# Trainium2: two transformer blocks on one core; no barrier behind the experts, the next layer's first pieces prepared later, the final norm with tokens on partitions

## The chip, the cores and the metric

The kernel runs on one core of one Trainium2 chip. The metric is the device time of one execution in microseconds (us), the median of the runs shown. The core has TensorE (PE, matrix products and transposes into the eight PSUM banks `ps`), VectorE (DVE), ScalarE (ACT), GpSimd (POOL) and SyncE (SP, which only issues transfers here). The engines run their own instruction lists and meet through semaphores.

## The reference

One block (four kinds of token mixing and a feed-forward part) is followed by two layers of a second block, for 256 tokens of width 1024 (and 256 context tokens that leave after the first of the two layers). The change touches how a layer of the second block ends, and the last norm:

```
        h2 = modulate(rmsnorm(x, g_norm2[i]), sh2, sc2)
        x = x + gt2 * ec_moe(h2, w_router[i], w_e1[i], w_e3[i], w_e2[i])
...
    return rmsnorm(x, g_final)

def ec_moe(h, w_r, w1, w3, w2):
...
    hid = jax.nn.silu(jnp.einsum('becd,edf->becf', xin, w1)) * jnp.einsum('becd,edf->becf', xin, w3)
    ye = jnp.einsum('becf,efd->becd', hid, w2) * gate[..., None].astype(h.dtype)
    return jax.vmap(lambda yb, ib: jnp.zeros((n, D), h.dtype).at[ib.reshape(-1)].add(yb.reshape(-1, D)))(ye, idx)

def rmsnorm(x, g):
    xf = x.astype(jnp.float32)
    y = xf * lax.rsqrt(jnp.mean(xf * xf, axis=-1, keepdims=True) + EPS)
    return y.astype(x.dtype) * g
```

Sixteen experts each take 32 of the 256 tokens of a stream and return 32 rows of 1024; these rows are scaled and added back at their tokens.

## The kernel before

Activations lie with features on partitions: `XT` holds 8 chunks `c` of 128 features, with 256 tokens (layer 1, the last one, `n = T`) or 512 (layer 0, with the context, `n = 2 * T`) along the row. All is float32. The instruction lists of the engines are written out by hand in the order of the program, each engine with a cursor that counts pieces of weights, PSUM banks and barriers. `barrier` is: each of PE, ACT, DVE and POOL finishes what it has, raises `stage_done`, and waits for the other three.

Weights outside the experts come as a stream of 1 MB transfers from SP's queue into a `ring` of 6 places. A piece (half a transfer) is taken apart before PE uses it: ACT copies it to `piece_hi` in a rounded format (`split_hi`, L492) and DVE or POOL writes the rest to `ring_lo` (`split_lo`, L501, L503). Three pieces are kept ahead; `split_ahead` does this for the first three pieces of the next layer, and in the kernel before it stands right at the end of the experts on ACT and on DVE, ahead of the barrier. The expert weights come as 2 MB blocks, into the ring and other places. The transfers for the next layer's ring are issued when the last blocks in the ring have been used.

For each expert PE makes two products with the weights (L2499), ACT and DVE form the hidden rows, PE turns them (L2552) and makes the third product. `save_expert` copies the result to `YE` (DVE L2568, ACT L2577). The rows of four experts are one group: PE places them at their tokens with `GT` (L2513) and DVE adds them to `XT`, scaled by `MOD` (L2522). The last group is left for `scatter_pe` (L620) and `scatter_dve` (L2636), behind the barrier.

Then comes the norm of the next stage. ACT squares each chunk of `XT` (`square_act`, L1028), POOL adds the squares of chunks 1 to 4 to those of chunk 0 (`squares_pool`, L1034), PE sums over the partitions with a product with ones (`norm_sums_pe`, L1053). Behind one more barrier DVE and ACT make the reciprocal root (L1117, L1089, L1121), PE spreads it over the partitions (L1067), ACT copies it out (L1095), and DVE multiplies `XT` by the gain and by it (L1103). ACT loads its table for the root ahead of that barrier (`table`, L1022). In layer 0 DVE also makes `gmod` for the next layer (L2033, L2034), ahead of the barrier. At the end of the program there is one more barrier, PE turns the normed chunks so that tokens lie on partitions (L618), ACT copies the four banks to `OUT` (L2654) and, behind a last barrier, issues one transfer of 1 MB to `out` (L2945).

Of the kernel before, what the change touches and what calls it, by code (L numbers as in the profile page):

```python
# [297 lines left out]
def build(nc, a, out):  # L298
    ctx = ExitStack()
    with ctx:  # L300
# [74 lines left out]
        stored = sem("stored")  # L375
        act_step = sem("act_step")
# [2194 lines left out]
        def experts_act(act, cur, st, layer):  # L2571
# [22 lines left out]
            split_ahead(act, cur)  # L2594

        def experts_dve(dve, cur, st, layer):
# [26 lines left out]
            split_ahead(dve, cur)  # L2623
# [7 lines left out]
        def scatter_dve(dve, cur, st, layer):  # L2631
            for c in range(DC):
                def op(bank, c=c):
                    for s in range(st):
                        tok = slice(s * T, (s + 1) * T)
                        ins = nc.vector.scalar_tensor_tensor(XT[:, c, tok], bank[:, tok], MOD[:, layer * MODC + 5 * DC + c, s:s + 1],  # L2636
                                                             XT[:, c, tok], ALU.mult, ALU.add)
                    return ins
                read_bank(dve, cur, True, op)
            cur.add("back", 24)  # L2640


        OUT = wk(8192, TT, D)

        def turn_out_pe(pe, cur):
            for m in range(TT):
                for h in range(2):
                    bank_parts(pe, cur, [(P, c * P, P, [(HF[:, 4 * h + c, m * P:(m + 1) * P], ident)])
                                         for c in range(4)], turn=True)

        def turn_out_act(act, cur):
            for m in range(TT):
                for h in range(2):
                    read_bank(act, cur, True, lambda bank, m=m, h=h: nc.scalar.activation(  # L2654
                        OUT[:, m, h * 512:(h + 1) * 512], bank, ACT.Copy))

# [8 lines left out]
        OUT_DONE = [17, 25]  # L2665
# [3 lines left out]
        def _(sp):  # L2669
# [75 lines left out]
            blocks(1)  # L2745


        @block.tensor
        def _(pe):
# [47 lines left out]
            for layer in range(LAYERS):  # L2797
# [44 lines left out]
        def _(act):  # L2842
# [55 lines left out]
            for layer in range(LAYERS):  # L2898
# [35 lines left out]
                barrier(act, cur)  # L2934
                for c in range(DC):
                    skip_banks(cur, 1)
                    square_act(act, cur, SQ_BACK, n, c, cur.g - 1)
                table(steps, ACT.Sqrt)
                barrier(act, cur)
            main_norm_act(act, cur, steps, T, split=False)  # L2940
            barrier(act, cur)
            turn_out_act(act, cur)
            barrier(act, cur)
            ended.append((cur.stage, cur.p, cur.g))
            act.dma_start(out.rearrange("a (m p) d -> p (a m) d", p=P), OUT).then_inc(stored, 16)  # L2945
            act.wait_ge(stored, 16)
# [3 lines left out]
        def _(dve):  # L2950
# [45 lines left out]
            for layer in range(LAYERS):  # L2996
# [37 lines left out]
                barrier(dve, cur)  # L3034
                scatter_dve(dve, cur, n // T, layer)
                if layer + 1 < LAYERS:
                    dve.wait_ge(loads, 16 * LOADS["par"][layer + 1])
                    gmod_dve(dve, steps, "g1", 6 * (layer + 1) + 1)
                barrier(dve, cur)
            main_norm_dve(dve, cur, steps, T, lambda c, s: p2("g_final", c), split=False)  # L3040
            barrier(dve, cur)
            skip_banks(cur, 4)
            barrier(dve, cur)
# [5 lines left out]
        def _(pool):  # L3049
# [32 lines left out]
            for layer in range(LAYERS):  # L3082
# [30 lines left out]
                barrier(pool, cur)  # L3113
                squares_pool(pool, cur, steps, SQ_BACK, n)
                barrier(pool, cur)
            barrier(pool, cur)
            barrier(pool, cur)
# [205 lines left out]
```

## Time and profile before

| | |
|---|---|
| median of 3 runs | 2837.45 us (2834.03 to 2837.53) |
| the profiled execution's own time | 2834.02 us |
| its span, first to last instruction | 2832.2 us |
| PE busy | 2541.3 us (90%) |
| DVE busy | 1045.9 us (37%) |
| ACT busy | 882.3 us (31%) |
| POOL busy | 426.8 us (15%) |
| mean granted TensorE clock | 0.980 of full |

The page is read so: the busy share says that PE bounds the whole, but the change touches two short places in which all engines take turns. For these the list of instructions in order of time is the view to read: each row has the start, the time to the end of the last of its instructions, the engine, the line, what is written and read, the count, and in brackets how long the engine had been idle and for whom. A name with a q (DVEq, ACTq) is the engine's queue: what is shown for L479 is the drain in `barrier`.

### The profile page before, as it was taken

How to read it: one execution, taken by the hardware profiler on the slowest of the kernel's cores; microseconds unless marked ns; L12 is line 12 of the kernel's file. 1: busy time of each engine (PE TensorE's matmuls, PEld its weight loads, DVE VectorE, ACT ScalarE, POOL GpSimd, SP SyncE). 2: the span in 40 equal slices, each digit the busy share in tenths (PEclk: the TensorE clock that was granted, in tenths of full speed). 3: DMA queues.
4: the chain of work that ended last, by engine and by line, in shares of the span. 5: the costliest groups of instructions: out<-in, count | busy, mean ns of one | idle time of the engine just before them, and what ended most of it. 6: DMA issues, size and time to landing. Idle time of an engine off the chain costs nothing. (4 is left out here: it accounts for less than half of the span.)

```text
span 2832.2 us, 36664 instructions
## 1 busy us (share of the span) xinstructions
PE 2541.3 (90%) x15228; PEld 1808.8 (64%) x15228; DVE 1045.9 (37%) x1526; ACT 882.3 (31%) x1395; POOL 426.8 (15%) x217
## 2 busy tenths in 40 slices
PE   7999989999999999899998788887998998887877
PEld 7888878899998778688852222224776983222223
DVE  4548632336764534444440011114455652000001
ACT  4465543344443343422231000002334441000001
POOL 0430017680000231000310000000132011000000
PEclk9999999999999999899999999999999999999998
DMA  5434327764543221322279999996212449999995
GB/s 215 164 135 163 107 73 298 298 231 170 180 165 134 75 71 45 149 104 90 102 316 427 428 427 428 427 428 253 104 60 86 164 179 373 428 428 428 428 427 247
DMA packets 66573, 669.50 MB, mean 236 GB/s; under 512 B 7264, under 2 KB 8432, under 8 KB 10736
## 3 DMA queue, kind: packets, MB, share of 16 engines
q1 hardware_dynamic: 63936, 654.62, 58.2%
q0 software_dynamic: 2208, 11.56, 1.2%
q8 instruction: 121, 1.98, 0.3%
q10 hardware_dynamic: 272, 1.05, 0.1%
q14 instruction: 36, 0.29, 0.0%
HBM read 666.13 MB, written 1.06 MB: 236 GB/s over the span
## 5 line engine op out<-in xcount | busy, mean ns | idle before, releaser
L593 PE MATMUL ps<-A,piece_hi 128*128 128x256 f32 (+1 forms) x1952 | 617.1, 316 | 20.6 <-ACTq L479 7.2
L594 PE MATMUL ps<-A,piece_hi 128*128 128x256 f32 (+1 forms) x1952 | 604.8, 310 | 0.0
L595 PE MATMUL ps<-A,ring_lo 128*128 128x256 f32 (+1 forms) x1952 | 604.4, 310 | 0.0
L492 ACT ACTIVATE piece_hi<-ring 128x1024 fp32r<-128x1024 f32 x378 | 393.3, 1054 | 210.5 <-DVEq L631 104.8
L2499 PE MATMUL ps<-ring,WK 128*64 128x512 f32 x1680 | 381.6, 598 | 81.2 <-DMA ring<-in_blocks 63.3
L593 PEld LDWEIGHTS ps<-A,piece_hi 128*128 128x128 f32 x1952 | 376.7, 193 | 59.9 <-issue 24.8
L503 POOL TENSOR_TENSOR ring_lo<-ring,piece_hi 128x1024 fp32r<-128x1024 f32 x123 | 312.4, 2551 | 680.1 <-ACT piece_hi L492 623.8
L501 DVE TENSOR_TENSOR ring_lo<-ring,piece_hi 128x1024 fp32r<-128x1024 f32 x255 | 317.3, 1249 | 255.1 <-ACT piece_hi L492 254.6
L595 PEld LDWEIGHTS ps<-A,ring_lo 128*128 128x128 f32 x1952 | 377.1, 193 | 18.1
L594 PEld LDWEIGHTS ps<-A,piece_hi 128*128 128x128 f32 x1952 | 377.2, 193 | 17.7
L2499 PEld LDWEIGHTS ps<-ring,WK 128*64 128x64 f32 x1680 | 113.0, 136 | 328.5 <-issue 193.9
L2617 DVE TENSOR_TENSOR WK<-WK,ps 128x512 f32<-128x512 f32 x32 | 22.0, 687 | 562.5 <-PE ps L2499 562.5
L1034 POOL TENSOR_TENSOR WK<-WK 128x512 f32<-128x512 f32 (+1 forms) x36 | 40.3, 1118 | 1050.2 <-ACT WK L1028 1049.5
L593 PE MATMUL ps<-WKR,piece_hi 128*128 128x256 f32 (+1 forms) x624 | 188.1, 302 | 1.0 <-DVE WKR L713 1.0
L594 PE MATMUL ps<-WKR,piece_hi 128*128 128x256 f32 (+1 forms) x624 | 186.7, 299 | 0.0
L595 PE MATMUL ps<-WKR,ring_lo 128*128 128x256 f32 (+1 forms) x624 | 186.7, 299 | 0.0
L2585 ACT ACTIVATE WK<-ps 128x512 f32<-128x512 f32 x32 | 19.1, 597 | 510.6 <-PE ps L2499 510.6
L593 PE MATMUL ps<-piece_hi,A 128*128 128x256 f32 (+1 forms) x480 | 156.9, 327 | 2.5 <-DVE WK L2107 2.3
L594 PE MATMUL ps<-ring_lo,A 128*128 128x256 f32 (+1 forms) x480 | 153.6, 320 | 0.0
L595 PE MATMUL ps<-piece_hi,A 128*128 128x256 f32 (+1 forms) x480 | 153.6, 320 | 0.0
L2499 PE MATMUL ps<-WK 128*64 128x512 f32 x576 | 131.0, 596 | 16.3 <-DMA WK<-in_blocks 13.5
L2499 PE MATMUL ps<-hi_place,WK 128*64 128x512 f32 x560 | 127.5, 597 | 16.2 <-DMA hi_place<-in_blocks 13.8
(277 smaller groups left out, 2991.5 us busy)
## 6 DMA issues: line engine op xcount, KB each, us to landing
ring<-in_stream SPq DMA_DIRECT2D x237, 1024.0 KB, 5.0
ring<-in_blocks SPq DMA_DIRECT2D x104, 2048.0 KB, 20.7
WK<-in_blocks SPq DMA_DIRECT2D x36, 2048.0 KB, 20.7
hi_place<-in_blocks SPq DMA_DIRECT2D x34, 2048.0 KB, 20.7
A_place<-in_blocks SPq DMA_DIRECT2D x15, 2048.0 KB, 25.6
WK<-in_na_bias POOLq DMA_DIRECT2D x2, 2048.0 KB, 7.9
WK<-cum_scratch POOLq DMA_DIRECT2D x1, 2048.0 KB, 11.0
ring<-in_blocks SPq DMA_DIRECT2D x2, 1024.0 KB, 18.7
```

Source lines behind the costliest of these rows:

```text
L492: nc.scalar.activation(piece_hi[:, no % 4, :], ring[:, slot, at:at + PIECE], ACT.Copy).then_inc(hi_done[no % 4], 1)
L501: nc.vector.tensor_tensor(to, of, hi, ALU.subtract).then_inc(lo_done[no % 4], 1)
L503: nc.gpsimd.tensor_tensor(to, of, hi, ALU.subtract).then_inc(lo_done[no % 4], 1)
L593: nc.tensor.matmul(out_, l[0], r[0], start=first, stop=False)
L594: nc.tensor.matmul(out_, l[0], r[1], start=False, stop=False)
L595: return nc.tensor.matmul(out_, l[1], r[0], start=False, stop=last)
L1034: ins = nc.gpsimd.tensor_tensor(sq[:, 0, 0:n], sq[:, 0, 0:n], sq[:, c, 0:n], ALU.add)
L2499: last = nc.tensor.matmul(ps[64 * n:64 * n + 64, bank, :].rearrange("p (a t) -> p a t", a=2), lhs, block_half(pe, layer, b, k % 4, n), sta ...
L2585: nc.scalar.activation(SG, ps[:, 2 * (e % 2), :], ACT.Silu).then_inc(moe_silu, 1)
L2617: nc.vector.tensor_tensor(HID[:, e % 2, :], SG, ps[:, 2 * (e % 2) + 1, :], ALU.mult).then_inc(moe_hid, 1)
```

## The change

1. The barrier behind the experts is gone in both layers. In its place `scatter_pe` waits for the saved rows (`moe_saved`) and, from chunk 2 on, for DVE's adds of the group before (`moe_added`), and `scatter_dve` waits for `moe_added`.
2. In layer 0 `split_ahead` stands behind the squares on ACT, and behind the adds on DVE, where it stood ahead of the barrier.
3. The end of layer 1 has no barriers. DVE multiplies each chunk of `XT` by the final gain right behind its add (`gain_dve`); PE turns the gained chunks 0 to 3, sums the squares, turns chunks 4 to 7; the reciprocal root, now one number for each partition, is applied while the banks are read: ACT reads the two banks of the first 128 tokens, DVE the two of the others. `norm_spread_pe` and its copy are not made. SP issues two transfers of 512 KB, one for each half of the tokens.

```
         def scatter_pe(pe, cur, st):
+            pe.wait_ge(moe_saved[0], cur.base("moe"))
+            pe.wait_ge(moe_saved[1], cur.base("moe"))
             for c in range(DC):
+                if c == 2:
+                    pe.wait_ge(moe_added, cur.base("back") + 24)
                 bank_parts(pe, cur, [(P, s * T, T, [(YE[:, s, 1, c * P:(c + 1) * P], GT[:, s, 3, :])])
                                      for s in range(st)])
...
+        GAINED = wk(4096, DC, T)
+        def turn_out_pe(pe, cur, h):
+            pe.wait_ge(gained, 4 * (h + 1))
             for m in range(TT):
+                bank_parts(pe, cur, [(P, c * P, P, [(GAINED[:, 4 * h + c, m * P:(m + 1) * P], ident)])
+                                     for c in range(4)], turn=True)
+        def gain_dve(dve, c, g, cur):
+            dve.wait_ge(bank_free[cur.bank(g)], cur.bank_use(1, g))
+            nc.vector.tensor_scalar(GAINED[:, c, :], XT[:, c, 0:T], p2("g_final", c), None, ALU.mult).then_inc(gained, 1)
+        def final_dve(dve, cur):
+            g0 = cur.g
+            def behind(c):
+                if c > 0:
+                    gain_dve(dve, c - 1, g0 + c - 1, cur)
+            scatter_dve(dve, cur, 1, LAYERS - 1, behind)
+            gain_dve(dve, DC - 1, cur.g - 1, cur)
...
+            nc.vector.tensor_scalar(nvar[:, 0:TT], ps[:, b, 0:2 * TT].rearrange("p (m t) -> p m t", t=2)[:, :, 0],
+                                    1.0 / D, EPS, ALU.mult, ALU.add).then_inc(bank_free[b], 1)
+            dve.wait_ge(norm_sd, cur.base("sd") + 1)
+            nc.vector.reciprocal(nvar[:, 0:TT], nvar[:, 0:TT]).then_inc(rstd_ready, 1)
+            dve.wait_ge(rstd_ready, NORMS)
+            for h, at in enumerate((g + 1, g + 4)):
+                dve.wait_ge(bank_full[cur.bank(at)], cur.bank_use(1, at))
+                nc.vector.tensor_scalar(OUT[:, 1, h * 512:(h + 1) * 512], ps[:, cur.bank(at), :], nvar[:, 1:2], None,
+                                        ALU.mult).then_inc(rows_dve, 1)
+        def final_act(act, cur, steps):
+            for c in range(DC):
+                skip_banks(cur, 1)
+                square_act(act, cur, SQ_BACK, T, c, cur.g - 1)
+            table(steps, ACT.Sqrt)
...
+            for h, at in enumerate((g, g + 3)):
+                act.wait_ge(bank_full[cur.bank(at)], cur.bank_use(1, at))
+                nc.scalar.activation(OUT[:, 0, h * 512:(h + 1) * 512], ps[:, cur.bank(at), :], ACT.Copy,
+                                     scale=nvar[:, 0:1]).then_inc(rows_act, 1)
...
+            sp.wait_ge(rows_act, 2)
+            sp.dma_start(rows[:, 0, :], OUT[:, 0, :]).then_inc(stored, 16)
+            sp.wait_ge(rows_dve, 2)
+            sp.dma_start(rows[:, 1, :], OUT[:, 1, :]).then_inc(stored, 16)
...
                 experts_pe(pe, cur, n // T, layer)
-                barrier(pe, cur)
                 scatter_pe(pe, cur, n // T)
-                norm_sums_pe(pe, cur, SQ_BACK, n)
-                barrier(pe, cur)
-            norm_spread_pe(pe, cur, T)
-            barrier(pe, cur)
-            turn_out_pe(pe, cur)
-            barrier(pe, cur)
+                if layer == LAYERS - 1:
+                    turn_out_pe(pe, cur, 0)
+                    norm_sums_pe(pe, cur, SQ_BACK, n)
+                    turn_out_pe(pe, cur, 1)
+                else:
+                    norm_sums_pe(pe, cur, SQ_BACK, n)
+                    barrier(pe, cur)
...
+                    for c in range(DC):
+                        skip_banks(cur, 1)
+                        square_act(act, cur, SQ_BACK, n, c, cur.g - 1)
+                    split_ahead(act, cur)
+                    table(steps, ACT.Sqrt)
+                    barrier(act, cur)
```

The order of ACT's instructions at the end of layer 0, from the copy of the hidden rows of the last expert on. Before:

```order
L2591 ACTIVATE WK<-ps 128x512 [waits moe_y,moe_turned]
L2577 ACTIVATE WK<-ps 32x512 [waits moe_y]
L2577 ACTIVATE WK<-ps 32x512
L492 ACTIVATE piece_hi<-ring 128x1024 [waits piece_used2,landed1]
L492 ACTIVATE piece_hi<-ring 128x1024 [waits piece_used3,landed1]
L492 ACTIVATE piece_hi<-ring 128x1024 [waits piece_used0,landed2]
L1028 ACTIVATE WK<-XT 128x512 [waits bank_free0,stage_done]
```

The same place of the changed kernel, to the table load; a line number there is 3 higher for the same line (L495 is L492, L1031 is L1028).

```order
L2580 ACTIVATE WK<-ps 32x512 [waits moe_y]
L2580 ACTIVATE WK<-ps 32x512
L1031 ACTIVATE WK<-XT 128x512 [waits bank_free0]
...
L1031 ACTIVATE WK<-XT 128x512 [waits bank_free7]
L495 ACTIVATE piece_hi<-ring 128x1024 [waits piece_used2,landed1]
L495 ACTIVATE piece_hi<-ring 128x1024 [waits piece_used3,landed1]
L495 ACTIVATE piece_hi<-ring 128x1024 [waits piece_used0,landed2]
L1025 ACT_TABLE_LOAD
```

The three first halves moved behind the eight squares, and the first square waits for its bank instead of the barrier. DVE at the same place of the changed kernel, from its last adds (L2642, before L2636) to the first instruction behind the barrier:

```order
L2642 SCALAR_TENSOR_TENSOR XT<-ps,MOD,XT 128x256 [waits bank_full7]
L2642 SCALAR_TENSOR_TENSOR XT<-ps,MOD,XT 128x256
L504 TENSOR_TENSOR ring_lo<-ring,piece_hi 128x1024 [waits hi_done2]
L504 TENSOR_TENSOR ring_lo<-ring,piece_hi 128x1024 [waits hi_done3]
L504 TENSOR_TENSOR ring_lo<-ring,piece_hi 128x1024 [waits hi_done0]
L2036 TENSOR_SCALAR gmod<-MOD 128x16 [waits loads]
L2037 TENSOR_TENSOR gmod<-gmod,par 128x16 [waits dve_step]
L1120 TENSOR_SCALAR nvar<-ps 128x4 [waits dve_step,bank_full0,stage_done]
```

The three second halves (L504) stood ahead of the adds and now stand between the last add and `gmod`. DVE at the end of the program, from the last group's adds on. Before:

```order
L2636 SCALAR_TENSOR_TENSOR XT<-ps,MOD,XT 128x256 [waits bank_full6]
L2636 SCALAR_TENSOR_TENSOR XT<-ps,MOD,XT 128x256 [waits bank_full7]
L1117 TENSOR_SCALAR nvar<-ps 128x2 [waits bank_full0,stage_done]
L1121 RECIPROCAL nvar<-nvar 128x2 [waits norm_sd]
L1103 SCALAR_TENSOR_TENSOR WK<-XT,par,WK 128x256 [waits bank_free1]
L1103 SCALAR_TENSOR_TENSOR WK<-XT,par,WK 128x256 x7
```

The same place now:

```order
L2642 SCALAR_TENSOR_TENSOR XT<-ps,MOD,XT 128x256 [waits bank_full5]
L2662 TENSOR_SCALAR WK<-XT,par 128x256 [waits bank_free4]
L2642 SCALAR_TENSOR_TENSOR XT<-ps,MOD,XT 128x256 [waits bank_full6]
L2662 TENSOR_SCALAR WK<-XT,par 128x256 [waits bank_free5]
L2642 SCALAR_TENSOR_TENSOR XT<-ps,MOD,XT 128x256 [waits bank_full7]
L2662 TENSOR_SCALAR WK<-XT,par 128x256 [waits bank_free6]
L2662 TENSOR_SCALAR WK<-XT,par 128x256 [waits bank_free7]
L2676 TENSOR_SCALAR nvar<-ps 128x2 [waits bank_full2]
L2679 RECIPROCAL nvar<-nvar 128x2 [waits norm_sd]
L2683 TENSOR_SCALAR WK<-ps,nvar 128x512 [waits bank_full1,rstd_ready]
L2683 TENSOR_SCALAR WK<-ps,nvar 128x512 [waits bank_full4]
```

The eight products with the gain (L2662) went in between the adds, and the eight products with gain and root (L1103) are gone; two reads of banks (L2683) came at the end.

## Rows read from the trace of the kernel before

**Rows 1.** Order of time, end of layer 0: start, length, engine, line, count, idle before.

```profile
1941.44 1.66 DVE L2522 SCALAR_TENSOR_TENSOR XT<-ps,MOD,XT 128x256 f32<-128x256 f32 x4
...
1944.99 2.00 ACT L492 ACTIVATE piece_hi<-ring 128x1024 fp32r<-128x1024 f32 x2 [3.77 <-DMA ring<-in_stream]
...
1948.69 1.23 DVE L501 TENSOR_TENSOR ring_lo<-ring,piece_hi 128x1024 fp32r<-128x1024 f32 x1 [0.26 <-ACT piece_hi L492]
...
1950.02 8.72 PE L620 MATMUL ps<-WK 128*128 128x256 f32 x32 [8.12 <-DVEq L479]
1952.20 0.88 DVE L2636 SCALAR_TENSOR_TENSOR XT<-ps,MOD,XT 128x256 f32<-128x256 f32 x2 [2.28 <-PE ps L620]
...
1953.60 6.06 DVE L2636 SCALAR_TENSOR_TENSOR XT<-ps,MOD,XT 128x256 f32<-128x256 f32 x14 [0.52 <-PE ps L620]
...
1955.29 5.31 POOL L1034 TENSOR_TENSOR WK<-WK 128x512 f32<-128x512 f32 x4 [470.88 <-ACT WK L1028]
...
1959.57 1.06 DVE L2033 TENSOR_SCALAR gmod<-MOD 128x16 f32<-128x16 f32 x1
1959.69 0.63 ACT L1028 ACTIVATE WK<-XT 128x512 f32<-128x512 f32 x1 [0.23 <-DVE XT L2636]
1960.34 1.28 ACT L1022 ACT_TABLE_LOAD   x1
...
1960.66 2.84 PE L1053 MATMUL ps<-const,WK 128*128 128x2 f32 x24 [0.89 <-POOL WK L1034]
...
1963.61 0.16 DVE L1117 TENSOR_SCALAR nvar<-ps 128x4 f32<-128x4 f32 x1 [2.76 <-PEq L479]
```

**Rows 2.** Order of time, end of the program.

```profile
2806.40 0.88 DVE L2522 SCALAR_TENSOR_TENSOR XT<-ps,MOD,XT 128x256 f32<-128x256 f32 x2
...
2807.38 3.72 PE L620 MATMUL ps<-WK 128*128 128x256 f32 x16 [0.68 <-DVEq L479]
2808.54 3.23 DVE L2636 SCALAR_TENSOR_TENSOR XT<-ps,MOD,XT 128x256 f32<-128x256 f32 x8 [1.26 <-PE ps L620]
2809.11 3.10 ACT L1028 ACTIVATE WK<-XT 128x256 f32<-128x256 f32 x8 [2.84 <-DVE XT L2636]
2810.01 3.14 POOL L1034 TENSOR_TENSOR WK<-WK 128x256 f32<-128x256 f32 x4 [457.87 <-ACT WK L1028]
...
2813.20 2.62 PE L1053 MATMUL ps<-const,WK 128*128 128x2 f32 x12 [1.05 <-POOL WK L1034]
...
2816.42 0.17 DVE L1121 RECIPROCAL nvar<-nvar 128x2 f32<-128x2 f32 x1 [0.33 <-ACT nvar L1089]
...
2823.22 3.67 PE L618 MATMUL ps<-const,WK 128*128 128x128 f32 x16 [3.81 <-DVEq L479]
...
2826.93 0.60 ACT L2654 ACTIVATE WK<-ps 128x512 f32<-128x512 f32 x1 [0.26 <-PE ps L618]
2827.63 0.42 ACTq L2945 DMA_DIRECT2D out<-WK  x1
```

**Rows 3.** Busy time by stretch: stretch, length, PE, PEld, DVE, ACT, POOL, PEclk, DMA, GB/s.

```profile
1990.00:2040.00 50.00, 48.44 (x270) 40.58 (x269) 15.72 (x18) 14.56 (x24) 7.13 (x3) 1.00 0.32 114
...
2812.40:2813.00 0.60, 0.00 (x0) 0.00 (x0) 0.00 (x0) 0.60 (x1) 0.58 (x1) 1.00 0.00 0
...
2813.40:2814.00 0.60, 0.60 (x5) 0.60 (x4) 0.00 (x0) 0.31 (x2) 0.00 (x0) 0.50 0.00 0
...
2829.00:2830.00 1.00, 0.00 (x0) 0.00 (x0) 0.00 (x0) 0.00 (x0) 0.00 (x0) 1.00 0.99 401
```

**Rows 4.** Order of time, POOL and DVE in the routing stage of layer 0.

```profile
1445.14 2.38 POOL L2405 TENSOR_TENSOR A<-WK,A 128x1024 fp32r<-128x1024 f32 x1
1445.51 2.16 DVE L2454 TENSOR_SCALAR WK<-WK 64x256 f32<-64x256 f32 x1
```

**Rows 5.** Groups by line and shape, DVE: count, busy us, mean ns, idle before.

```profile
L700 DVE TENSOR_SCALAR WK<-ps 128x512 f32<-128x512 f32 x18 | 12.4, 691 | 65.1 <-PE ps L595 64.9 <-DVE WK L2110 0.2
...
L1731 DVE TENSOR_SCALAR WK<-WK,small 128x256 f32<-128x256 f32 x8 | 2.2, 350 | 0.7 <-ACTq L1702 0.7
```

More of the change, by code:

```diff
@@ L2629, in scatter_pe, with scatter_dve @@
             cur.add("back", 24)
-        def scatter_dve(dve, cur, st, layer):
+        def scatter_dve(dve, cur, st, layer, behind=lambda c: None):
+            dve.wait_ge(moe_added, cur.base("back") + 24)
             for c in range(DC):
@@ L2639, in scatter_dve @@
                 read_bank(dve, cur, True, op)
+                behind(c)
             cur.add("back", 24)
         OUT = wk(8192, TT, D)
-        def turn_out_pe(pe, cur):
+        GAINED = wk(4096, DC, T)
+        NORMS = 3 + 2 * LAYERS
+        def turn_out_pe(pe, cur, h):
+            pe.wait_ge(gained, 4 * (h + 1))
             for m in range(TT):
-                for h in range(2):
-                    bank_parts(pe, cur, [(P, c * P, P, [(HF[:, 4 * h + c, m * P:(m + 1) * P], ident)])
-                                         for c in range(4)], turn=True)
@@ L2651, in turn_out_act @@
[L2651 to L2655, printed above, removed]
+                bank_parts(pe, cur, [(P, c * P, P, [(GAINED[:, 4 * h + c, m * P:(m + 1) * P], ident)])
[3 more added lines that the diff above has]
+            nc.vector.tensor_scalar(GAINED[:, c, :], XT[:, c, 0:T], p2("g_final", c), None, ALU.mult).then_inc(gained, 1)
@@ new lines, in final_act @@
+        def final_act(act, cur, steps):
[3 more added lines that the diff above has]
+            table(steps, ACT.Sqrt)
+            g = cur.g
+            skip_banks(cur, 5)
+            act.wait_ge(bank_free[cur.bank(g + 2)], cur.bank_use(1, g + 2))
+            nc.scalar.activation(nvar[:, 0:TT], nvar[:, 0:TT], ACT.Sqrt).then_inc(norm_sd, 1)
+            act.wait_ge(rstd_ready, NORMS)
+            for h, at in enumerate((g, g + 3)):
+                act.wait_ge(bank_full[cur.bank(at)], cur.bank_use(1, at))
+                nc.scalar.activation(OUT[:, 0, h * 512:(h + 1) * 512], ps[:, cur.bank(at), :], ACT.Copy,
+                                     scale=nvar[:, 0:1]).then_inc(rows_act, 1)
@@ L2745, in _ @@
             blocks(1)
+            rows = out.rearrange("a (m p) d -> p (a m) d", p=P)
+            sp.wait_ge(rows_act, 2)
+            sp.dma_start(rows[:, 0, :], OUT[:, 0, :]).then_inc(stored, 16)
+            sp.wait_ge(rows_dve, 2)
+            sp.dma_start(rows[:, 1, :], OUT[:, 1, :]).then_inc(stored, 16)
+            sp.wait_ge(stored, 32)
         @block.tensor
@@ L2933, in _ @@
                 experts_act(act, cur, n // T, layer)
[L2934 to L2943, printed above, removed]
+                if layer == LAYERS - 1:
+                    final_act(act, cur, steps)
+                else:
+                    for c in range(DC):
[4 more added lines that the diff above has]
+                    barrier(act, cur)
             ended.append((cur.stage, cur.p, cur.g))
-            act.dma_start(out.rearrange("a (m p) d -> p (a m) d", p=P), OUT).then_inc(stored, 16)
-            act.wait_ge(stored, 16)
         @block.vector
@@ L3112, in _ @@
                     pool.wait_ge(loads, 16 * n_loads)
-                barrier(pool, cur)
                 squares_pool(pool, cur, steps, SQ_BACK, n)
-                barrier(pool, cur)
-            barrier(pool, cur)
-            barrier(pool, cur)
+                if layer < LAYERS - 1:
+                    barrier(pool, cur)
             assert cur.stage == ended[0][0], (cur.stage, ended)
```

25 lines of the change are left out of this document (14 added, 11 removed).

## The prediction

> **What bounds the kernel now.** I read the busy table first: PE is busy nine tenths of the span, but none of its products is removed except a few at the end. So the change can only be worth what PE waits at its two places, and for these I read the instructions in order of time, then stretches with the granted clock.
>
> End of layer 0 [rows 1]. The last row of PE ahead of the barrier ends at 1941.90 (8.12 us of idle before 1950.02), DVE's last adds of the group before end at 1943.10. The barrier opens at 1950.02, because the three pieces of the next layer are prepared ahead of it: ACT finds the first landed only at 1944.99, and DVE's last second half ends at 1949.92. Then adds, squares, POOL's sums and PE's sums follow one another up to 1963.50, and the next barrier opens at 1963.6.
>
> End of the program [rows 2]. From PE's last group at 2806.70 (0.68 idle before 2807.38) all is one chain with no cover: adds to 2811.77, POOL to 2813.15, PE's sums to 2815.82, root to 2816.59, spread and products to 2823.1, turning, reading, and one transfer issued at 2827.63; the span ends 4.57 us later, at 2832.2.
>
> **Layer 0, step by step.** Times are on the scale of the kernel before.
>
> Without the barrier PE begins the last group at 1941.9: the saved rows are done before DVE's adds start at 1941.44. Its wait for `moe_added` at chunk 2 is met at 1943.1, when the first two chunks are nearly done. A chunk takes 0.86 us (14 adds, two to a chunk, in 6.06 us [rows 1]). For one product DVE starts 1.16 us behind PE [rows 2], with two it is 1.6, but PE can be under way from 1941.7 since rows overlap; I take 1943.3 for DVE's first add, and 16 adds at 0.433 end at 1950.2, where they end at 1959.66 now. The last square ends 0.66 behind: 1950.85. POOL started 1.69 us behind the first add of chunk 1 (1953.60 to 1955.29); that add is now at 1944.2, POOL runs 1945.9 to 1951.2, PE's sums end 2.9 later, at 1954.1.
>
> What was ahead of the barrier is now behind: on ACT three first halves of 1.0 us, 1950.85 to 1953.85, and the table with its small activation, 1.5 us, to 1955.35. The transfers have all landed by then, so the 3.77 us of waiting for the first is gone. On DVE three second halves at 1.2 us begin behind the first first half, 1951.9, and end at 1955.5; `gmod`, 1.06 us and a short one (1959.57 to 1960.85), ends at 1956.8. This work was hidden in the wait for the transfers; it now ends last, 2.7 us behind PE's sums. The barrier opens at 1956.9 instead of 1963.6. **Layer 0: 6.7 us less.** Bounds: if PE's sums were the last the gain would be 9.4; if the first products of layer 1 run longer at the lower clock, because PE stood idle for those 2.7 us, it loses up to as much again: 4.0. POOL and SP have nothing moved past them here but the wait of POOL for the stage, and the 2 MB bias transfer behind the next barrier, which moves along with it.
>
> **End of the program, step by step** [rows 2, 5]. PE begins at 2806.70, DVE's adds of the group before end at 2807.28, so DVE's first add comes 1.16 behind PE's start, at 2807.8: 0.7 earlier than now. Adds follow at 0.40. Now the gains stand between them. One such product out of SBUF takes 0.35 us by itself, eight in a row 0.27 each (L1731, 2.2 us for eight [rows 5]). No row has it beside POOL's adds of this place, but a row has the same operation beside another of POOL's: at 1445.51 DVE's product took 2.16 us, and it ended 0.15 us behind POOL's instruction, which had begun earlier [rows 4]. The adds from PSUM beside POOL keep their 0.40 (8 in 3.23). So I take it that each gain that meets POOL waits for POOL's end. POOL starts 1.47 behind the first add, 2809.3; its four adds of 0.785, with 0.2 of a gain between each two, end at 2813.1, as now. DVE meanwhile passes one chunk per POOL add, 1.0 us: adds 3 to 6 start at 2810.3, 2811.2, 2812.2, 2813.2, the last at 2813.9, ending 2814.35, 2.6 later than now. The last square ends at 2814.8, the table at 2816.3. Gain 3 is done at 2812.2, and PE turns the first four chunks.
>
> The Trainium skill has a rule for this, in "SBUF — State Buffer", section "Who interferes with whom": a `tensor_scalar` of that kind takes the port pair shared with GpSimd, and whoever comes second waits for the whole instruction. This case's row of 2.16 us agrees with it; what a sum without it would be is the first rival.
>
> The clock decides the rest. It fell from full (2.4 GHz) to half (1.2 GHz) at about 2813.2, while PE had only short work and gaps [rows 3], and PE's 12 sums took 0.218 us each. PE now has a gap from 2810.1 to 2812.2, so I take half: 8 turns at 0.23 (16 took 3.67) end at 2814.1, 16 sums at 2817.6, the root 0.77 later (2815.82 to 2816.59) at 2818.4, the second 8 turns at 2819.45, DVE's read of the last bank, 0.69 [rows 5], at 2820.2. The transfer is half as large; at 401 GB/s [rows 3] half is 1.3 us, so from issue to end 3.3 to 4.57, I take 3.5: 2823.7. At full clock the turns cost 0.95, the sums end at 2815.3, the table is last at 2816.3, the root 2816.8, two reads of 0.69 each 2818.2, then 1 MB in flight, 4.7: 2822.9. Removed on the way are the spread, the eight products, half the reads, and four drains. **End of the program: 8.5 or 9.3 less, I take 9.0.** ACT's two reads (0.60 each) and the first transfer lie beside DVE's.
>
> **Sum.** 6.7 + 9.0 = 15.7 less than the profiled execution's own 2834.0: 2818.3. The runs shown lie at two levels, 2834.0 and 2837.5, with the median on the upper one and the profiled execution on the lower; from the median the same difference gives 2821.7. I put the time between, at 2820. What lies around the span (1.8 us) stays.
>
> **Rivals.**
> - *Gains and POOL don't hinder each other.* For it: adds beside POOL don't slow. Against it: the row of 2.16 us. Then the chain is add and gain at 0.67, the last square 2813.0, table 2814.5, end 2821.3: 10.9 less there, 17.6 in all, 2816.4 to 2819.9. Chance 0.17.
> - *Layer 0 gives its gain back to the clock.* The last of the new work leaves PE idle for 2.7 us ahead of the barrier; if PE's clock then stays at half into layer 1, each us of full-speed PE work done at half costs one more us, since PE is busy 48.4 of 50 us there [rows 3]. 3 to 10 us of it leave a time of 2821 to 2830 (0.13); 10 us or more leave no difference to be measured (0.05); from 21.4 us on (15.7 and the 5.7 of 0.2%) the kernel is slower, 2840 or more (0.03). Against it: with 8.12 us of idle at the same place now, PE's adds are back at 0.86 a chunk from 1953.6 on, 3.6 us after it began [rows 1].
> - *The change doesn't do what it says in layer 0*, the halves being as late behind the squares as ahead of them: it would need a wait for a transfer behind 1950.85, and the last of the three was handled by 1949.92. It counts in the second rival's first case.
>
> **How the numbers follow.** The forecast, both parts as summed, has 0.62: 2816.5 to 2824. With the first rival at its low end and part of the second at its high end, the range is 2815 to 2826. Differences under 0.2%, 5.7 us, can't be told from none. Faster 0.62 + 0.17 + 0.13 = 0.92, same 0.05, slower 0.03.
>
> **What the profile of the changed kernel would show.** End of layer 0: PE's last group follows the group before without a gap; the first halves start right behind the last square with no wait for a transfer; the last to reach the barrier is DVE, with `gmod`, 2 to 3 us behind PE's sums; from PE's last group row to the root 7 us less. End: some of the gains take 0.8 to 1.0 us where the others take 0.35, and POOL's four adds stretch from 3.1 to 3.8 us; the clock shows 0.50 in the sums; the last transfer is issued some 14 us behind PE's last expert group, where it is 21 now. The prediction is wrong if the gains don't stretch, if ACT's table ends well behind the sums, or if the stretch behind the layer 0 barrier shows half the clock for longer than the 2 to 3 us of now.

## The result, and the profile of the changed kernel

| | before | after |
|---|---|---|
| median | 2837.49 us (2834.03 to 2838.48, 4 runs) | 2814.03 us (2811.89 to 2814.3, 4 runs) |
| the profiled execution's own time | 2834.02 us | 2813.95 us |
| its span | 2832.2 us | 2811.8 us |
| PE busy | 2541.3 us | 2535.6 us |
| DVE, ACT, POOL busy | 1045.9, 882.3, 426.8 us | 1043.1, 880.5, 427.2 us |
| mean granted TensorE clock | 0.980 | 0.982 |

The ratio is 0.9917, with a 95% interval of 0.9903 to 0.9931: faster, by 0.8%. The direction was foreseen with 0.92; the 2820 forecast is 6.0 us too high, and the time lies 1 us below the range of 2815 to 2826.

End of layer 0, in order of time. The rows answer to [rows 1], with other line numbers for the same lines (L623 for L620, L2642 for L2636, L504 for L501); L2516 is PE's last group but one.

```profile
1940.99 1.99 PE L2516 MATMUL ps<-WK 128*128 128x256 f32 x8
...
1942.53 1.66 DVE L2525 SCALAR_TENSOR_TENSOR XT<-ps,MOD,XT 128x256 f32<-128x256 f32 x4
...
1942.82 7.07 PE L623 MATMUL ps<-WK 128*128 128x256 f32 x32
1944.22 6.59 DVE L2642 SCALAR_TENSOR_TENSOR XT<-ps,MOD,XT 128x256 f32<-128x256 f32 x16
...
1946.71 5.32 POOL L1037 TENSOR_TENSOR WK<-WK 128x512 f32<-128x512 f32 x4 [460.95 <-ACT WK L1031]
...
1950.84 0.63 ACT L1031 ACTIVATE WK<-XT 128x512 f32<-128x512 f32 x1 [0.23 <-DVE XT L2642]
1951.38 2.94 ACT L495 ACTIVATE piece_hi<-ring 128x1024 fp32r<-128x1024 f32 x3
...
1952.08 3.04 PE L1056 MATMUL ps<-const,WK 128*128 128x2 f32 x24 [1.17 <-POOL WK L1037]
1952.45 3.50 DVE L504 TENSOR_TENSOR ring_lo<-ring,piece_hi 128x1024 fp32r<-128x1024 f32 x3 [1.64 <-ACT piece_hi L495]
1954.33 1.28 ACT L1025 ACT_TABLE_LOAD   x1
...
1955.86 0.17 DVE L2036 TENSOR_SCALAR gmod<-MOD 128x16 f32<-128x16 f32 x1
...
1956.46 0.16 DVE L1120 TENSOR_SCALAR nvar<-ps 128x4 f32<-128x4 f32 x1 [0.22 <-DVEq L482]
```

PE's last group (L623) has no idle time in brackets, where the barrier cost 8.12 us. ACT's three first halves run as one block behind the last square, with no wait for a transfer. The last to the barrier is DVE, 1.1 us behind PE's sums, which end at 1955.12 (forecast: 2 to 3 us). From the row of L2516 to L1120 it takes 15.47 us; before it took 23.70 (1939.91 to 1963.61).

End of the program, answering to [rows 2]. L2662 is the product with the gain, L2679 the reciprocal root, L2683 DVE's reading.

```profile
2796.66 1.13 PE L2516 MATMUL ps<-WK 128*128 128x256 f32 x4
...
2797.63 3.65 PE L623 MATMUL ps<-WK 128*128 128x256 f32 x16
2798.41 0.88 DVE L2642 SCALAR_TENSOR_TENSOR XT<-ps,MOD,XT 128x256 f32<-128x256 f32 x2
...
2799.88 3.32 POOL L1037 TENSOR_TENSOR WK<-WK 128x256 f32<-128x256 f32 x4 [456.64 <-ACT WK L1031]
...
2801.66 0.47 DVE L2642 SCALAR_TENSOR_TENSOR XT<-ps,MOD,XT 128x256 f32<-128x256 f32 x1
...
2801.80 1.10 PE L621 MATMUL ps<-const,WK 128*128 128x128 f32 x8 [0.51 <-DVE WK L2662]
2802.73 2.34 PE L1056 MATMUL ps<-const,WK 128*128 128x2 f32 x16
...
2803.28 0.47 DVE L2642 SCALAR_TENSOR_TENSOR XT<-ps,MOD,XT 128x256 f32<-128x256 f32 x1
...
2804.21 1.28 ACT L1025 ACT_TABLE_LOAD   x1
...
2804.93 1.95 PE L621 MATMUL ps<-const,WK 128*128 128x128 f32 x8
...
2805.98 0.17 DVE L2679 RECIPROCAL nvar<-nvar 128x2 f32<-128x2 f32 x1 [0.71 <-ACT nvar L2694]
...
2806.91 0.75 DVE L2683 TENSOR_SCALAR WK<-ps,nvar 128x512 f32<-128x512 f32 x1
...
2807.86 0.43 SPq L2794 DMA_DIRECT2D out<-WK  x1
```

A chunk on DVE takes 0.81 us (two from the add at 2801.66 to the one at 2803.28). PE's gap ahead of the turns is 0.51 us, not 2.1. From L2516 to the end of the span it takes 15.16 us; before 26.66 (2805.57 to 2832.23). The last transfer is issued 10.1 us behind the end of PE's group L2516 (2797.79), where the forecast said 14.

The first two gains take 0.34 us. The others meet POOL's adds; in short stretches each instruction of the two has a row of its own:

```profile
2799.86 0.34 DVE L2662 TENSOR_SCALAR WK<-XT,par 128x256 f32<-128x256 f32 x1
2799.88 0.91 POOL L1037 TENSOR_TENSOR WK<-WK 128x256 f32<-128x256 f32 x1 [456.64 <-ACT WK L1031]
...
2801.67 0.73 POOL L1037 TENSOR_TENSOR WK<-WK 128x256 f32<-128x256 f32 x1
2802.05 0.49 DVE L2662 TENSOR_SCALAR WK<-XT,par 128x256 f32<-128x256 f32 x1
```

The gain of the second pair ends at 2802.55, 0.15 us behind the POOL add that had begun before it (2802.40), and so do the other three that meet one. In the first pair the gain began first, and POOL's add takes 0.91 us where the other three take 0.73. POOL's next adds start 0.80 to 0.81 us apart, as in the kernel before.

Two stretches answer to [rows 3] (length, busy us of each engine, clock, DMA share, GB/s). PE's sums lie in the first, which is mostly at full clock; half clock came at 2804.5, 0.6 us before the sums ended, and the second turns ran at it.

```profile
2802.70:2805.10 2.40, 2.40 (x19) 2.34 (x18) 1.57 (x5) 1.72 (x3) 0.50 (x1) 0.87 0.00 0
2805.10:2807.00 1.90, 1.78 (x8) 1.38 (x7) 1.15 (x4) 1.62 (x5) 0.00 (x0) 0.50 0.00 0
```

**A table by place.** For every profiled execution I cut the span at three rows: PE's first instruction of its last group but one (L2516 and its like) in layer 0, the first DVE instruction of the root (L1120) behind it, the same group in layer 1. The code of the stretches "to layer 0's end" and "layer 1" is not touched by the change. The rows of experiments stand here too, so that they can be compared.

| | to layer 0's end | end of layer 0 | layer 1 | end of program | span |
|---|---|---|---|---|---|
| before | 1939.9 | 23.70 | 842.0 | 26.66 | 2832.2 |
| before again (e11) | 1939.3 | 23.72 | 843.2 | 24.57 | 2830.8 |
| before again (e12) | 1941.3 | 23.84 | 842.5 | 26.68 | 2834.3 |
| after | 1941.0 | 15.47 | 840.2 | 15.16 | 2811.8 |
| after again (e5) | 1938.9 | 15.47 | 840.2 | 15.15 | 2809.8 |
| after again (e9) | 1941.0 | 15.47 | 842.8 | 15.13 | 2814.3 |
| after again (e10) | 1938.7 | 15.47 | 840.4 | 15.13 | 2809.7 |
| layer 0 alone (e1) | 1936.5 | 15.47 | 840.5 | 23.21 | 2815.7 |
| end of program alone (e2) | 1944.4 | 23.74 | 845.1 | 15.14 | 2828.4 |
| halves ahead (e3) | 1941.4 | 22.94 | 842.5 | 15.15 | 2822.0 |
| gains behind (e4) | 1943.3 | 15.47 | 843.5 | 17.50 | 2819.7 |
| barrier kept (e6) | 1939.2 | 17.04 | 842.2 | 15.15 | 2813.5 |
| no sums on POOL (e7) | 1939.4 | 15.47 | 840.6 | 16.26 | 2811.7 |
| three together (e8) | 1944.0 | 16.21 | 845.9 | 15.70 | 2821.8 |

In the pair that was profiled first the two places give 8.23 and 11.50 us, 19.7 of the 20.1 between the executions' own times.

### The profile page after: what moved, and what is told of

Its sections match the earlier page's. It is cut to its first block, busy times and chain, and to the rows that moved or that the text cites. A ratio compares the mean times of both kernels' runs of the same rounds, so it can differ in the third digit from the quotient of the medians.

```text
span 2811.8 us, 36625 instructions
## 1 busy us (share of the span) xinstructions
PE 2535.6 (90%) x15220; PEld 1804.1 (64%) x15220; DVE 1043.1 (37%) x1528; ACT 880.5 (31%) x1392; POOL 427.2 (15%) x217
## 3 DMA queue, kind: packets, MB, share of 16 engines
HBM read 666.13 MB, written 1.06 MB: 237 GB/s over the span
## 4 chain that ended last, share of the span: by engine, by line
PE 54%; DMA 21%; DVE 6%; ACT 3%; issue 2%; PEld 2%; POOL 1%; DVEq 0%; POOLq 0%; ACTq 0%; PEldq 0%
DMA ring<-in_blocks 16%; PE ps L596 12%; PE ps L598 12%; PE ps L597 12%; PE ps L2502 10%; DMA WK<-in_blocks 2%; DMA hi_place<-in_blocks 2%; PE ps L2008 1%; PE ps L815 1%; POOL A L1794 1%; PE ps L784 1%; PE ps L623 1%; PE ps L801 1%; PE ps L604 1%; ACT WK L859 1%
## 5 line engine op out<-in xcount | busy, mean ns | idle before, releaser
L495 ACT ACTIVATE piece_hi<-ring 128x1024 fp32r<-128x1024 f32 x378 | 393.1, 1054 | 205.8 <-DVEq L634 104.8
L504 DVE TENSOR_TENSOR ring_lo<-ring,piece_hi 128x1024 fp32r<-128x1024 f32 x255 | 317.2, 1249 | 255.5 <-ACT piece_hi L495 255.1
## 6 DMA issues: line engine op xcount, KB each, us to landing
WK<-cum_scratch POOLq DMA_DIRECT2D x1, 2048.0 KB, 10.9
```

The lines of the kernel that those rows point to most:

```text
L495: nc.scalar.activation(piece_hi[:, no % 4, :], ring[:, slot, at:at + PIECE], ACT.Copy).then_inc(hi_done[no % 4], 1)
L504: nc.vector.tensor_tensor(to, of, hi, ALU.subtract).then_inc(lo_done[no % 4], 1)
```

## The experiments

Ratios are to the kernel before, with their 95% intervals. Edits are to the changed kernel.

**e1, layer 0 alone.** The end of the program is the old one, with its barriers.

```
+                if layer == LAYERS - 1:
+                    barrier(pe, cur)
                 scatter_pe(pe, cur, n // T)
...
-                    turn_out_pe(pe, cur, 0)
-                    norm_sums_pe(pe, cur, SQ_BACK, n)
-                    turn_out_pe(pe, cur, 1)
+            norm_sums_pe(pe, cur, SQ_BACK, n)
+            barrier(pe, cur)
+            norm_spread_pe(pe, cur, T)
```

> The changed end of layer 0 (no barrier, first pieces prepared behind the squares), with the end of the program as before. Theory 'the two places': the profiles show 8.3 us less at the end of layer 0 and 11.4 less at the end of the program, and the rest of the measured 23.5 us is where the clock's low stretches happened to fall. Then this kernel gains 8.3: 2829 us (2827 to 2831). Rival 'elsewhere': the shift of layer 1 brings 3 to 4 us more by itself, in every run; then it is 2825 to 2826, and the alignment of its profile with the one before shows the extra in layer 1's stages.

**e2, the end of the program alone.** Layer 0 ends as before.

```
+                    split_ahead(act, cur)
+                    barrier(act, cur)
                     for c in range(DC):
                         skip_banks(cur, 1)
                         square_act(act, cur, SQ_BACK, n, c, cur.g - 1)
-                    split_ahead(act, cur)
```

> The changed end of the program, with the end of layer 0 as before. Theory 'the two places': 11.4 us less, 2826 us (2824 to 2828), and all stages ahead of the last expert as in the kernel before. Rival 'elsewhere': nothing ahead of the last expert can change, so it is 2826 as well, and only the sum of this run and the one with layer 0 alone tells: 19.7 by the first theory, 23.5 by the rival. In the profile the sums of squares run at full clock if the short gap of PE decides it.

Measured: e1 2824.58 (ratio 0.9966, 0.9952 to 0.9979), e2 2825.7 (0.9963, 0.9949 to 0.9977). The kernel before beside them had a median of 2835.57, so the medians of the parts are 11.0 and 9.9 us under it, together 20.9. For e1 2829 (2827 to 2831) was expected from its place alone, and 2825 to 2826 if something were gained elsewhere too; its interval, 2822 to 2830 us, holds both, so the totals don't tell 19.7 us in all from 23.5. e2 lies in its range of 2824 to 2828, and its sums ran at full clock (2.13 us for 16). The table says more: the place that is changed has the length that it has in the whole change (15.47, 15.14), and the other one that of before.

**e3, the halves ahead again, no barrier.**

```
+                    split_ahead(dve, cur)
                     scatter_dve(dve, cur, n // T, layer)
-                    split_ahead(dve, cur)
```

and the same on ACT, ahead of the squares.

> The changed kernel, but in layer 0 the first three pieces are prepared where they were, ahead of the adds and squares; the barrier stays away. Theory 'the order is the gain': DVE's adds stand behind its second halves, which wait for the transfers, so the adds begin at about the same time as before, the gain of layer 0 shrinks from 8.3 to under 1.5 us, and the whole is 2821 (2819 to 2823). Rival 'the barrier is the gain': PE no longer waits for anybody, and it stays at 2814 to 2816. gmod should take 1.06 us again, beside POOL's adds, where it took 0.17 in the changed kernel.

**e6, the barrier kept in layer 0, the halves behind.** Each engine has its `barrier` back, here PE's.

```
+                if layer < LAYERS - 1:
+                    barrier(pe, cur)
                 scatter_pe(pe, cur, n // T)
```

> The changed kernel, with the barrier behind the experts of layer 0 put back, the first pieces still prepared behind the squares. Theory 'the order is the gain': the barrier itself costs what its drains cost, 0.5 to 1 us in the place (15.47 becomes 16 to 16.7); with the run of halves ahead (22.9) this shows that the order alone brings nearly all. Rival: barrier and order bring it only together, and the place goes back to over 18 us.

Measured: e3 2825.82 (0.9968, 0.9957 to 0.9978), above its range of 2819 to 2823; e6 2815.87 (0.9942, 0.9929 to 0.9956). In the table the end of layer 0 is 22.94 in e3 and 17.04 in e6, where 16 to 16.7 was expected. Leaving out the barrier alone gives 0.8 of the 8.2 us (with PE's 24 sums at 5.28 us for 2.84 before), and putting it back costs 1.6. In order of time, e3:

```profile
1946.44 2.01 ACT L495 ACTIVATE piece_hi<-ring 128x1024 fp32r<-128x1024 f32 x2 [3.70 <-DMA ring<-in_stream]
1947.53 3.69 DVE L504 TENSOR_TENSOR ring_lo<-ring,piece_hi 128x1024 fp32r<-128x1024 f32 x3 [2.90 <-ACT piece_hi L495]
...
1951.14 6.35 DVE L2642 SCALAR_TENSOR_TENSOR XT<-ps,MOD,XT 128x256 f32<-128x256 f32 x16
...
1959.00 5.28 PE L1056 MATMUL ps<-const,WK 128*128 128x2 f32 x24 [0.42 <-POOL WK L1037]
```

ACT waits 3.70 us for a transfer whether there is a barrier or not, and DVE's adds stand behind the halves. The last 2.2 of the 7.5 us are PE's clock: its sums take 5.28 for 3.04, behind a wait that the changed order does not have. `gmod` was expected to take 1.06 us there and took 0.18: it began 0.16 us before one of POOL's adds ended, and ended 0.03 behind it, as in the kernel before. In e6 the drains cost PE 1.30 us:

```profile
1942.47 7.17 PE L623 MATMUL ps<-WK 128*128 128x256 f32 x32 [1.30 <-DVEq L482]
1943.74 6.82 DVE L2642 SCALAR_TENSOR_TENSOR XT<-ps,MOD,XT 128x256 f32<-128x256 f32 x16 [1.37 <-PE ps L623]
```

**e4, the gains behind all adds.**

```
-            scatter_dve(dve, cur, 1, LAYERS - 1, behind)
-            gain_dve(dve, DC - 1, cur.g - 1, cur)
+            scatter_dve(dve, cur, 1, LAYERS - 1)
+            for c in range(DC):
+                gain_dve(dve, c, g0 + c, cur)
```

> The changed kernel, but the eight products with the final gain stand behind all eight adds. Theory 'gains meet POOL': five of the gains took 0.43 to 0.49 us between the adds for 0.34; behind the adds the last add ends 2 us earlier (adds at 0.40), the last square and the table too, but gain 3 is done about 1.2 us later, PE's gap in front of the turns grows from 0.5 to about 1.7 us, and the whole is within 1.5 us of the changed kernel on either side: 2813 to 2815.5. If the gap of PE sets the clock, the sums run at half here (16 in 3.5 us), which costs 1 us more. Rival: the order of the gains costs nothing and the end stays within 0.3 us in the profile.

Measured 2817.51 (0.9936, 0.9922 to 0.9949); the end of the program takes 17.50, 2.35 more. In order of time:

```profile
2805.46 3.15 POOL L1037 TENSOR_TENSOR WK<-WK 128x256 f32<-128x256 f32 x4 [457.14 <-ACT WK L1031]
2807.30 3.03 DVE L2662 TENSOR_SCALAR WK<-XT,par 128x256 f32<-128x256 f32 x8
2809.34 1.09 PE L621 MATMUL ps<-const,WK 128*128 128x128 f32 x8 [2.47 <-DVE WK L2662]
2810.26 3.11 PE L1056 MATMUL ps<-const,WK 128*128 128x2 f32 x16
```

The expected time was 2813 to 2815.5. POOL has no gain beside it until 2807.30 and needs 3.15 (3.32 with gains between), but the first two gains meet its last two adds and take far more than in the changed kernel:

```profile
2807.30 0.65 DVE L2662 TENSOR_SCALAR WK<-XT,par 128x256 f32<-128x256 f32 x1
...
2807.87 0.88 DVE L2662 TENSOR_SCALAR WK<-XT,par 128x256 f32<-128x256 f32 x1
2807.88 0.73 POOL L1037 TENSOR_TENSOR WK<-WK 128x256 f32<-128x256 f32 x1
```

Again each ends 0.15 us behind POOL's add (2807.80 and 2808.61). PE then sits idle for 2.47 us ahead of the first turns, and its sums take 3.11 for 2.34. The gap did not bring the lower clock sooner: it came at 2810.6, 8.35 us behind the start of L2516, and in the changed kernel 7.8 behind it. The sums had begun 1.95 us later (8.02 for 6.07 behind L2516), so more of them lay behind the fall. The gains between the adds win although they have to wait for POOL.

**e7, the last squares summed on PE.** POOL adds nothing at the end of layer 1; PE sums all eight chunks, four ahead of the turns and four behind. Nothing of the computation is left out.

```
+        def final_pe(pe, cur):
...
+            sums(range(4))
+            turn_out_pe(pe, cur, 0)
+            sums(range(4, DC)).then_inc(bank_full[b], 1)
...
+            turn_out_pe(pe, cur, 1)
...
-                squares_pool(pool, cur, steps, SQ_BACK, n)
                 if layer < LAYERS - 1:
+                    squares_pool(pool, cur, steps, SQ_BACK, n)
```

> The changed kernel, but at the end of the program POOL adds no squares: PE sums all eight chunks, the first four ahead of its first turns. Theory 'the gains wait for POOL': every gain takes 0.34 to 0.35 us, the chunk goes from 0.80 to 0.66 us, the last add ends 0.6 to 0.8 us earlier, and the place from 15.15 to about 14.4. Rival 'the stretch is something else (the read behind the write of the add)': gains stay at 0.43 to 0.49 and the place at 15.1.

Measured 2814.42 (0.9935, 0.9921 to 0.9948). The eight gains, least, median and longest in ns, first without POOL's adds beside them:

```profile
L2680 DVE TENSOR_SCALAR WK<-XT,par x8: 345/345/349, 2798.0 to 2802.2; 128x256 f32<-128x256 f32 x8
```

then in the changed kernel:

```profile
L2662 DVE TENSOR_SCALAR WK<-XT,par x8: 339/388/494, 2799.2 to 2803.9; 128x256 f32<-128x256 f32 x8
```

So POOL is what lengthens them, here by up to 0.15 us each, and not the read behind the write of the add. A chunk takes 0.65 us instead of 0.81, close to the 0.67 of my first rival. The place was expected at 14.4 us and took 16.26, 1.1 more than in the changed kernel. PE now has 16 products ahead of its first turns and began these 1.0 us later (6.17 us behind L2516, for 5.14), and its second sums ran mostly at half clock:

```profile
2799.89 1.84 PE L2668 MATMUL ps<-const,WK 128*128 128x2 f32 x16
...
2801.60 1.07 PE L621 MATMUL ps<-const,WK 128*128 128x128 f32 x8
...
2802.50 2.84 PE L2668 MATMUL ps<-const,WK 128*128 128x2 f32 x16
...
2805.21 1.95 PE L621 MATMUL ps<-const,WK 128*128 128x128 f32 x8
```

The first 16 products, of the same kind, took 1.84 and the last 2.84, half a us more than in the changed kernel. The clock fell 7.7 us behind L2516, much as there (7.8). So two thirds of the delay of the sums are the work that PE took over, and one third is the clock. This is one profile of that kernel.

**e8, three edits together.** e7; the table loaded in the last expert of both layers; in layer 0 two first halves behind squares 4 and 5, two second halves on DVE ahead of `gmod`, the third behind it. Nothing of the computation is left out.

```
+                if e == EXPERTS - 1:
+                    table(steps, ACT.Sqrt)
                 act.wait_ge(moe_turned, n + 1)
...
+                        if c in (4, 5):
+                            split_hi(act, cur)
                     split_ahead(act, cur)
-                    table(steps, ACT.Sqrt)
```

> The changed kernel with what its profile points to: the table for the root is loaded in ACT's idle time of the last expert in both layers, PE sums all squares at the end of the program (no POOL), and in layer 0 two first halves stand behind squares 4 and 5 and gmod ahead of the last second half. Theory 'the chain is ACT and DVE': the end of layer 0 goes from 15.47 to 14.4 to 14.9, the end of the program from 15.15 to 13.0 to 13.6; together 2.5 us less than the changed kernel. Rival: PE's sums and turns end last at half clock, and the end of the program stays above 14.3.

Measured 2818.85 (0.9945, 0.9931 to 0.9958): no gain over the change, where 2.5 us were expected. The end of layer 0 took 16.21 (0.7 more), the end of the program 15.70 (0.5 more); there PE's second sums began 7.07 us behind L2516, as in e7, and PE's turns were last, the rival that I had named. What went wrong in layer 0:

```profile
1949.74 6.36 POOL L1037 TENSOR_TENSOR WK<-WK 128x512 f32<-128x512 f32 x4 [461.00 <-ACT WK L1031]
...
1953.76 3.42 DVE L504 TENSOR_TENSOR ring_lo<-ring,piece_hi 128x1024 fp32r<-128x1024 f32 x2
...
1956.15 3.97 PE L1056 MATMUL ps<-const,WK 128*128 128x2 f32 x24 [1.58 <-POOL WK L1037]
```

The second halves, now beside POOL's adds, take 3.42 for two (2.4 alone), and POOL takes 6.36 for 5.32. PE gets the sums later, behind 1.58 us of idle, and runs them mostly at half clock. Starting the halves behind the last square, as the change does, happens to miss POOL.

**e5, e9 and e10, the changed kernel again; e11 and e12, the kernel before again.** The same files, with no edit, beside the other experiments, to learn what two runs of one kernel differ by.

> The changed kernel once more, unchanged. In five profiles so far the end of layer 0 (last group of the experts to the next layer's root) took 15.47 us wherever it was changed and 23.7 where it was not, and the changed end of the program 15.15; the stretches that the change doesn't touch varied by 8 us ahead of it (1936.5 to 1944.4) and by 5 us behind it (840.2 to 845.1), with the clock's low stretches. Theory 'the clock falls where it falls': the four runs near 2814 were at the good end, new runs spread over 2812 to 2822 with a median of 2816 to 2819. Rival 'a gain elsewhere': the median stays at 2814 within 1 us.

> The changed kernel a third time. Nine runs of it so far lie between 2811.7 and 2814.9, while runs of the other kernels, whose first 1940 us are the same program, spread over 4 to 11 us, and in ten profiles that first stretch took 1936.5 to 1944.4. Theory 'the clock falls where it falls': some of the new runs lie above 2816. Rival 'the changed kernel is steadier': all five lie under 2815 again.

> The same kernel again, for the spread: what is said of the run before holds for it, and of the profile that the two changed places take 15.47 and 15.15 us while the stretches between them vary.

> The kernel before, once more with a profile of its own. Its end of layer 0 takes 23.7 us again. Its end of the program took 26.66 in the first profile and 23.21 in the kernel that has the same end, with the clock low or full: here it is between the two. If it is 23.2 the change of the end is worth 8.1 us in this pair, if 26.7 11.5.

> The same for a third profile of the kernel before: 23.7 at the end of layer 0, 23.2 to 26.7 at the end of the program, and 840 to 846 between, longer where the low stretches of the clock sum to more.

Measured: e5 2812.3 (0.9924, 0.9911 to 0.9938), e9 2813.52 (0.9924, 0.9909 to 0.9938), e10 2815.75 (0.9933, 0.9919 to 0.9947), e11 2835.92 (1.0005, 0.9995 to 1.0015), e12 2836.59 (1.0005, 0.9996 to 1.0014). e5 met neither of its expectations (2816 to 2819, or 2814 within 1 us). Of the new runs of e9 and e10 three lie above 2816, so the guess that all would lie under 2815 is refuted. All runs together, the changed kernel has a median of 2813.95 (19 runs, 2811.7 to 2817.3), the kernel before one of 2835.5 (71 runs, 2828.7 to 2842.7): 21.6 us, 0.76%. Untouched work spreads: the first 1940 us of identical code lie between 1936.5 and 1944.4 in the table. Summed over the trace's clock, 61 to 75 us of it are at half clock; the three longest (e2, e8, e4) have 75.1 each, but the shortest (e1) has 68.3 and the kernel before 64.9, so the clock explains only part of the spread.

In three profiles of the kernel before, the end of the program takes 24.57 or 26.7 us, by where the clock falls, and in e1, which has the same end, 23.21. PE's 12 sums, in e11 and then in e12:

```profile
2813.90 1.50 PE L1053 MATMUL ps<-const,WK 128*128 128x2 f32 x12 [1.05 <-POOL WK L1034]
```

```profile
2815.31 2.72 PE L1053 MATMUL ps<-const,WK 128*128 128x2 f32 x12 [1.06 <-POOL WK L1034]
```

## Why the prediction was wrong, and what it had right

The direction and the main mechanisms were right, and the time was not: 2814.03 lies below the range, since both places gained more than the sum had it. The steps that failed are the 1.06 us of `gmod`, and at the end of the program the pace of DVE beside POOL and the time of its first add. The forecast of 2820 against the 2813.95 of the profiled execution is 6.05 us: 1.5 from layer 0, 2.5 from the end of the program, 1.7 from having put the time between the executions' own 2834.0 and the median, and 0.3 from the untouched rest.

**Layer 0, 8.2 for 6.7.** The step that failed is `gmod`, costed from its row beside POOL's adds (1.06 us); at its new place POOL is done, and it took 0.17. By the sum's own times POOL is done at 1951.2, long before `gmod`, so the wait should not have been counted. With the adds, which ended 0.5 earlier than worked out (16 at 0.412, not 0.433, from a first add 0.2 earlier), that is 1.4 of the 1.5 us. The order of events was as foretold, with DVE last at the barrier. e3 and e6 show that the gain comes from the order, not from leaving out the barrier: the halves waited for a transfer, and all the rest stood behind them.

**End of the program, 11.5 for 9.0.** On the scale of the kernel before the end came at 2820.7, where the sum had 2823.2. Of these 2.5 us 1.7 are DVE's last add, which ended that much earlier than 2814.35, 0.5 is the time from the last read to the end of the span (4.15 us at the end of the changed kernel; the sum had 4.7 at full clock), and 0.3 is the clock, where I had stood between the two sums.

The first failed step is "its four adds of 0.785, with 0.2 of a gain between each two", from which came one chunk per 1.0 us. That "each gain that meets POOL waits for POOL's end" was right, to 0.15 us, at every gain that met one; but a gain that has waited adds nothing to POOL's pace. POOL's adds kept their 0.81 us, four took 3.32 and not 3.8, and DVE did pass one chunk per POOL add, in 0.81. At their first meeting the order was the other one: the gain had begun 0.02 us before POOL, POOL waited, and DVE's fourth add came at once, where the sum let it wait for POOL's first add. From the first add to the last it took 4.87 us, not 6.1: 1.2 of the 1.7 us. The other 0.5 is the start: the first add came 0.78 us behind PE's, not 1.16, and PE's came 0.2 earlier. Behind a barrier the same interval was 1.16 in the kernel before and 0.83 in e1; why it differs stays open.

The Trainium skill says in "SBUF — State Buffer", section "Who interferes with whom", that the first of the two keeps the shared ports for its whole instruction and the second waits. The traces agree: gains that came second ended 0.15 us behind POOL's add in the changed kernel and in e4 (up to 0.88 us long), POOL's add took 0.91 for 0.73 where it came second, and in e7, without POOL, every gain takes 0.345. What it costs is set by what is left of the add: here each gain began while POOL's had some 0.3 us to run, and lost 0.08 to 0.15.

The second failed step is "PE now has a gap from 2810.1 to 2812.2, so I take half": the gap was 0.51 us, the sums ran mostly at full clock (2.34 us for 16), and the root waited for ACT's table, as I had worked out for full clock. The reason given, the gap, isn't borne out either: e4 has a gap of 2.47 us and its clock fell no sooner; what came later ran at half. Against the kernel before, whose end took 26.66, 26.68 and 24.57 us (and 23.21 in e1), the changed end gives 8.1 to 11.5 us; with e11 as the base it is 9.4, near the forecast. What decides when the clock falls stays open.

**The rivals.** "Gains and POOL don't hinder each other" is false as a mechanism (e7), but its number, 10.9 less, is the nearer one, by luck: the toll was 0.16 us a chunk and not 0.33. Of "layer 0 gives its gain back to the clock" the sign did show: the first 5 us of layer 1 are at a clock of 0.51 against 0.68, which is 4.9 us of half clock against 3.2, and the forecast had called more than 2 to 3 us a sign of being wrong. But the next 95 us are at full clock in both, and layer 1 took no longer. The same rows after and before:

```profile
1956.46:1961.46 5.00, 5.00 (x14) 4.06 (x15) 2.07 (x7) 2.07 (x6) 0.55 (x1) 0.51 0.99 344
1961.46:1971.46 10.00, 10.00 (x45) 8.25 (x45) 10.00 (x26) 5.96 (x14) 0.00 (x0) 1.00 0.21 87
```

```profile
1963.61:1968.61 5.00, 4.85 (x18) 4.12 (x18) 1.84 (x6) 1.85 (x6) 0.55 (x1) 0.68 0.72 251
1968.61:1978.61 10.00, 9.34 (x41) 7.43 (x40) 10.00 (x27) 5.96 (x14) 0.00 (x0) 1.00 0.21 87
```

The halves came in time, against the third. Of the other two signs of being wrong, the gains did stretch, and ACT's table with its small activation ended 0.6 us behind the sums, which was to be expected at full clock.

**The range.** It was too narrow below: with both places short by 4 us together, it left no room for the spread of some 3 us either way that executions of one kernel have here.

**Open.** Layer 1 takes 840.2 to 842.8 us after and 842.0 to 843.2 before, though its code is the same. e9's 842.8, and 842.2 and 843.5 in e6 and e4, show that the changed kernel has no fixed advantage there; that 1 us of it is steady can't be excluded from seven profiles. The medians of all runs differ by 21.6 us and the two places by 16.3 to 19.7; where the rest lies is not shown.

## What to carry to other kernels

Ask of a barrier what stands ahead of it on each engine: here the wait was for a transfer, and moving the work that needed it gave at least four times what leaving out the barrier did (6.7 against 1.6 us). Where two engines take turns, cost the collision by the pace of the one that is already busy: DVE's gains, wherever they came, ended right behind POOL's add, and POOL's pace stayed at 0.81 us. In a chain at the end of a program, short products that come late can fall to half clock and cost nearly double there (12 sums 2.72 us for 1.50), so work moved onto PE (e7) costs both its own time and that. And compare stretches rather than totals, since identical code spread by 8 us.

## What the runs showed of the hardware

- A DVE product of 128x256 out of SBUF took 0.34 to 0.35 us alone. Beside POOL's adds of the same shape it ended 0.15 us behind the add that it met: 0.42 to 0.50 us long in seven profiles of the changed end, 0.65 and 0.88 in e4. POOL's adds kept their 0.81 us, except the one that came second (0.91 long for 0.73). With the pieces of 128x1024 in e8 one add of POOL took 2.31 us for 1.27, and one second half 2.29 for 1.22. The adds from PSUM beside POOL started 0.40 apart in [rows 2].
- `gmod`, 128x16, took 0.96 to 1.07 us in the profiles where it met an add of POOL early, 0.18 in e3, where 0.16 us of the add was left, and 0.17 without POOL.
- At the end of the program DVE's first add came 0.78 us behind PE's start when it followed DVE's own work, and 1.16 (three profiles) or 0.83 (e1) behind a barrier.
- Two transfers of 512 KB left 0.39 us apart, and the span ended 3.94 to 3.96 us behind the issue of the second; with one of 1 MB it was 4.60 in three profiles of the kernel before and 4.43 in e1.
- The end of the program took 15.13 to 15.16 us in seven profiles, whether PE's sums took 2.13 or 2.50: there the table on ACT is last.
